# A hybrid HGRN2 and RWKV-7 layer: the front half of the RWKV stage issued as one stream across groups

**Trace summary.** One profiled execution on the slowest core, in us unless ns is written; L12 is line 12 of the kernel. 1 busy time (PEld: TensorE's weight loads), 2 busy tenths in 40 slices (PEclk: granted clock), 3 DMA queues, 4 the chain that ended last, 5 costly groups with the idle time before them and its releaser, 6 DMA issues.

```text
span 3414.7 us, 34345 instructions; the slowest of 8 cores (3395.0 to 3414.7 us)
## 1 busy us (share of the span) xinstructions
PE 1728.6 (51%) x13105; PEld 1047.5 (31%) x13105; DVE 1513.8 (44%) x3656; ACT 1169.4 (34%) x2907; POOL 84.8 (2%) x107
## 2 busy tenths in 40 slices
PE   0424445794433437783444447853434433356596
PEld 0213333341223334331233333321223322343343
DVE  0344544352455544453345553443345454534355
ACT  0444443213444443213444442114333444321212
POOL 0000000000000000000000000100000000000000
PEclk9756556996665567996665658986655555556898
DMA  8110021585300030893200033881320000222183
GB/s 168 25 25 1 1 32 43 88 129 122 50 1 1 1 50 26 115 156 75 43 1 1 1 50 62 129 161 38 64 70 1 1 1 1 48 44 60 23 133 71
DMA packets 128151, 179.91 MB, mean 53 GB/s; under 512 B 28305, under 2 KB 74129, under 8 KB 127858
## 3 DMA queue, kind: packets, MB, share of 16 engines
q0 software_dynamic: 83952, 133.25, 25.5%
q1 hardware_dynamic: 44034, 44.46, 4.3%
HBM read 295.53 MB, written 15.41 MB: 91 GB/s over the span
## 4 chain that ended last, share of the span: by engine, by line
PE 38%; DVE 26%; ACT 22%; DMA 9%; issue 3%; another core or an unknown queue 1%; DVEq 0%; POOL 0%; SPq 0%; ACTq 0%; POOLq 0%
PE ps L337 37%; DVE sb_scr L349 15%; ACT sb_scr L344 8%; ACT sb_scr L368 6%; DVE sb_scr L358 4%; ACT L344 2%; DMA y_p<-sb_scr 2%; DMA sb_ring<-w_in 2%; PE ps L340 2%; ACT sb_scr L346 2%; DMA sb_scr<-swk 2%; DVE sb_scr L353 2%; ACT sb_carry L344 1%; DVE sb_Hr L358 1%; DVE sb_scr L361 1%
## 5 line engine op out<-in xcount | busy, mean ns | idle before, releaser
L337 PE MATMUL ps<-sb_hT,sb_ring 128*128 128x512 bf16 (+3 forms) x4256 | 645.4, 312 | 155.4 <-ACT sb_scr L344 76.6
L337 PE MATMUL ps<-sb_scr 128*128 128x128 bf16 (+4 forms) x4888 | 506.5, 271 | 391.7 <-ACT sb_scr L368 299.6
L349 DVE TENSOR_TENSOR sb_scr<-sb_scr 64x128 bf16<-64x128 f32 (+13 forms) x1301 | 487.4, 384 | 442.2 <-ACT sb_scr L344 379.7
L337 PEld LDWEIGHTS ps<-sb_scr 128*128 128x128 bf16 (+3 forms) x4888 | 388.2, 138 | 484.6 <-ACT sb_scr L368 298.5
L337 PEld LDWEIGHTS ps<-sb_hT,sb_ring 128*128 128x128 bf16 x4256 | 355.9, 111 | 413.0 <-ACT sb_scr L344 78.8
L349 DVE TENSOR_TENSOR sb_scr<-sb_scr,ps 128x512 f32<-128x512 f32 (+2 forms) x434 | 290.6, 670 | 308.6 <-PE ps L337 172.4
L340 PE MATMUL ps<-sb_cst,sb_scr 128*128 128x128 bf16 (+3 forms) x816 | 96.2, 279 | 618.6 <-DVE sb_scr L358 305.8
L344 ACT ACTIVATE sb_scr<-ps 128x512 f32<-128x512 f32 (+2 forms) x297 | 155.5, 526 | 625.5 <-PE ps L337 623.4
L337 PE MATMUL ps<-sb_ring,sb_scr 128*128 128x512 bf16 (+1 forms) x1360 | 327.8, 395 | 31.8 <-DVE sb_scr L349 31.8
L368 ACT CAST sb_scr<-ps 128x512 bf16<-128x512 f32 (+1 forms) x407 | 215.3, 592 | 191.9 <-PE ps L337 191.5
L340 PEld LDWEIGHTS ps<-sb_cst,sb_scr 128*128 128x128 bf16 (+3 forms) x816 | 67.6, 132 | 652.3 <-DVE sb_scr L358 319.1
(11 more groups left out here) (74 smaller groups left out, 1356.2 us busy)
## 6 DMA issues: line engine op xcount, KB each, us to landing
sb_ring<-w_in POOLq DMA_DIRECT2D x20, 2048.0 KB, 22.3
sb_ring<-w_up POOLq DMA_DIRECT2D x32, 1024.0 KB, 14.3
sb_ring<-w_down POOLq DMA_DIRECT2D x32, 1024.0 KB, 9.9
sb_scr<-xp SPq DMA_DIRECT2D x32, 512.0 KB, 5.2
sb_ring<-w_out POOLq DMA_DIRECT2D x4, 2048.0 KB, 22.0
y_p<-sb_scr SPq DMA_DIRECT2D x16, 512.0 KB, 3.6
sb_ring<-w_in POOLq DMA_DIRECT2D x4, 1536.0 KB, 23.7
sb_ring<-w_a_out POOLq DMA_DIRECT2D x4, 1024.0 KB, 10.5
```

What stands on the lines that cost most here:

```text
L337: P.op("pe", lambda e: e.matmul(out, lhsT, rhs, start=start, stop=stop), r, w)
L349: P.op(eng, lambda e: e.tensor_tensor(out, a, b, op), r, w)
```

**Timings so far.**

| | before |
|---|---|
| time, median of 2 runs | 3431.22 us (3413.04 to 3449.39) |
| profiled execution, its own time | 3416.42 us |
| its span (slowest core) | 3414.7 us (cores 3395.0 to 3414.7) |
| TensorE busy | 1728.6 us (51%) |
| VectorE busy | 1513.8 us (44%) |
| ScalarE busy | 1169.4 us (34%) |
| chain that ended last | PE 38%, DVE 26%, ACT 22%, DMA 9% |

**Task.**

```python
def _layer(x, h_prev, ...):
  h = _rmsnorm(x, norm_mix_g)
  u = einsum('btd,dc->btc', h, w_in)            # D_MODEL 1024 -> 5888 columns
  o_a, s_a_new = _hgrn2_branch(u_a, ...)        # 4 heads, state 128x128
  o_b, s_b_new = _rwkv7_branch(u_b, u_b_prev, ...)   # 8 heads, state 64x64
  x = x + (gate_a * (o_a @ w_a_out) + gate_b * (o_b @ w_b_out)) @ w_out
  h2 = _rmsnorm(x, norm_mlp_g)
  x = x + square(relu(h2 @ w_up)) @ w_down

def _rwkv7_branch(...):
  xm = ub + (up - ub) * mu_shift                # up: the token before
  r, k, v, wd, ad, gd = columns of xm
  logw = -DECAY_SCALE * sigmoid(w_decay0 + tanh(wd) @ w_decay_up)
  a = sigmoid(a0 + ad @ w_aaa_up);  g = sigmoid(gd) @ w_gate_up
  kk = normalised (k * k_k);  k = k * (1 + (a - 1) * k_a)
  def step(S, xs):                              # over the tokens
    sk = einsum('bhij,bhj->bhi', S, kkt)
    S = S * wt - sk * (kkt * at) + vt * kt
    return S, einsum('bhij,bhj->bhi', S, rt)
  o = (group norm of y + bonus) * g
```

**Modification.** All H1 generators of a block are joined into one stream. Each item is tagged with its group and with whether the next piece is a projection (1) or something later (2). While H2 of group t is issued, one item of the stream is issued per step of H2, and the stream may go on to the end of H1 of group t+1 and through the projections of group t+2 (with the LoRA part behind the last of them, up to the first decay step). Ahead of the first H2 it goes through H1 of group 0 and the projections of group 1. Buffers are as before.

```diff
                 for jb in range(14):
-                    yield
+                    yield 1
                     pa = pst[6 + jb % 2]
...
             else:
-                _drain(H1(*work[0], 0))
+                def _h1_stream():
+                    for gi2, g2 in enumerate(work):
+                        for tag in H1(*g2, gi2 % 2):
+                            yield (gi2, 1 if tag == 1 else 2)
+                        yield (gi2, 3)
+                stream_ = _h1_stream()
+                last_ = {"it": None}
+
+                def _step():
+                    try:
+                        last_["it"] = next(stream_)
+                    except StopIteration:
+                        last_["it"] = None
+
+                def _allowed(t_):
+                    it = last_["it"]
+                    if it is None:
+                        return False
+                    return it[0] <= t_ + 1 or (it[0] == t_ + 2 and it[1] == 1)
+
+                _step()
+                while _allowed(-1):
+                    _step()
                 for gi_, g in enumerate(work):
-                    gens_ = [H2(*g, gi_ % 2)]
-                    if gi_ + 1 < len(work):
-                        gens_.append(H1(*work[gi_ + 1], (gi_ + 1) % 2))
-                    alive_ = [True] * len(gens_)
-                    while any(alive_):
-                        for k_ in range(len(gens_)):
-                            if alive_[k_]:
-                                try:
-                                    next(gens_[k_])
-                                except StopIteration:
-                                    alive_[k_] = False
+                    h2_ = H2(*g, gi_ % 2)
+                    alive_ = True
+                    while alive_ or _allowed(gi_):
+                        if alive_:
+                            try:
+                                next(h2_)
+                            except StopIteration:
+                                alive_ = False
+                        if _allowed(gi_):
+                            _step()
```

**Predicted.** No engine was taken as full; interleaved chains in in-order queues set the time. About +7 us in two periods gave +14 us a block, +42 us in three, less slack about +30: 3460 us, range 3405 to 3505.

**Outcome.** New time over old: 1.0091, so slower.

| | before | after |
|---|---|---|
| time, median | 3417.15 us (10 runs) | 3445.94 us (11 runs) |
| profiled execution, its span | 3414.7 us | 3445.6 us |
| TensorE, VectorE, ScalarE busy | 1728.6, 1513.8, 1169.4 us | 1715.7, 1517.6, 1170.1 us |

The ratio is 1.0091, with a 95% interval of 1.0065 to 1.0118: the changed kernel is slower by about 30 us. In some executions of either kernel a part of the chip showed a lower granted clock and the time was one or two per cent longer; the ratio leaves these out, the medians do not. (More runs were made of the kernel before; their median is 14 us under that of the two runs given at the top.)

The account below looks back on a forecast made before the run.

Parts of the forecast that it names:

- No engine is full; the pairing sets the time: RWKV stage, first three blocks: in-order queues and interleaved chains of two half-stages set the time; work unchanged, period 94.3 us.
- The state, 11.9 us alone, loses its cover: RWKV loop: the state part disappeared under four decay steps (28 us); losing that cover costs 12 us a period.
- Gram and decay steps nearly add up on VectorE: RWKV loop: the decay part now meets the gram, both want VectorE, hiding only about one and a half inversion levels.
- The inversion levels hidden under the decay steps and the projections no longer left over give back part: RWKV loop: moving three and a half levels with projections, not five, saves about 9 us; no leftover projections gives back 5.
- projections that stand beside the state and in the ending: RWKV loop: seven projections there cost an estimated 1.3 us each, 9 us more a period.
- The third turn loses its projections, the prologue gains them, even: RWKV stage: third period loses some 17 us of projections, prologue gains them with their LoRA step, 17.6 us: even.
- The sum: RWKV stage: about +7 us in two periods, +14 us a block, +42 us in three, about +30 after slack.
- slack in the queues: Deduction from the three blocks' total: some slack in the queues lowers +42 us to about +30.
- The other side: Rival, RWKV loop: gram fills decay waits, projections fill TensorE's state gaps; period 8 us shorter, 3380 us; no separate chance given.

**Why the prediction was right.**

The forecast was about 30 us more time, inside 2%; the time went from 3417.15 to 3445.94 us, ratio 1.0091 (1.0065 to 1.0118). The main cause is the new pairing in the RWKV stage: the state update, which had been hidden under the LoRA part and the decay steps, now stands beside projections and is exposed. Leaving the state out shortens a turn of the old loop (the H2 of one group, which is gram, inversion, state update and ending, with the pieces of the next H1s beside it, which are projections, LoRA part and decay steps) by 3.1 us and a turn of the new one by 17.3 us.

1. *No engine is full; the pairing sets the time.* Right. Busy times stayed within 1% (VectorE 1513.8 and 1517.6 us), and yet a turn of the loop with projections in it rose from 94.3 to 101.7 us. The Trainium skill's page "Perfetto Trace Analysis", section "Optimization Strategy", says that interleaving stretches in which different engines are contended may improve a kernel. The trace agrees only in part: interleaving paid for state and decay, and state and projections interleaved took 21.4 us, more than the 11.9 and 5.6 us that they take alone.

2. *The state, 11.9 us alone, loses its cover.* Right, and the main term, though the cover was not the decay steps alone. A decay step is a chain on VectorE and ScalarE (7.08 us), in which TensorE has one matmul; the second chunk's 64 matmuls and the few copies fit into its waits and cost 1.6 us there. The first chunk lay beside a projection and the LoRA part and cost 1.5 us. Beside six projections the state took 21.4 us, in a chain that was 51% matmuls: in each step a projection's eight matmuls, and then its three ScalarE instructions, stand in the same in-order queues as the state's next copy. That this order is what lengthens the chain is read from the chain; another order in the queues was not run. The loss of cover was put at 12 us a turn; the two runs without the state give 17.3 - 3.1 = 14.2.

3. *Gram and decay steps nearly add up on VectorE.* Right. From the first decay step to the second it took 10.4 us (379.35 to 389.75) instead of 7.08; the gram's VectorE instructions between them take 3.4. But this is not the loss: the gram had cost its time before as well, and holding the decay steps back until both grams were issued left the state's 21 us as they were (a turn of 98.3 us). A second inversion level then lay under the decay steps and gave 6.4 us back, but the gram ahead of them cost 6.5; the 3.3 us by which the turn got shorter came at its end, from which the LoRA part had moved beside the next gram.

4. *The inversion levels hidden under the decay steps and the projections no longer left over give back part.* Right: without the state the new order is 6.8 us a turn faster (84.4 against 91.2). The terms of the forecast beside the 12 us for the state are -9 and -5 for these two and +9 for projections that stand beside the state and in the ending, together -5. The last rests on an estimate of 1.3 us a projection; beside the state six of them added 9.5 us (21.4 - 11.9), 1.6 each. Measured, -6.8 for these and 14.2 for the state give the +7.4 of the turn; the forecast was +7, so the two misses nearly cancelled.

5. *The third turn loses its projections, the prologue gains them, even.* Nearly. The third turn fell by 20.1 us, forecast 17; prologue and first turn rose by 22.7, where 17.6 and 7 were forecast. With the run ahead kept for the prologue alone, and the old pairing behind it, prologue and first turn together took 3.2 us fewer than before and the kernel 3409.97 us, ratio 0.9944 (0.9919 to 0.997). So this part of the change is a small gain.

6. *The sum.* +14 us a block was forecast, cut to about 10 for "slack in the queues" without a row for it; measured +10.0 in the first block. No run shows slack of that kind: the third turn fell by 3.1 us more than forecast, and prologue with first turn rose by 1.9 less. The direction and the main term were reasoned; that the total agrees to a microsecond is luck. The predicted 3460 us lies 14 us above the time, which is the difference between the median that it started from (3431.22, two runs) and that of more runs (3417.15).

The other side, a turn shorter by 8 us because projections fill the gaps of the state, did not come: the projections filled no gaps there, they lengthened the chain from 11.9 to 21.4 us.

**What to carry to other kernels.**

When two half-stages are interleaved, ask of each pair which one's chain the other disappears under, and price the pair by the trace. A change of pairing gives up the old cover as well as gaining a new one. Here a short serial chain of small matmuls and copies hid well under a chain on other engines, and badly beside six groups of matmuls and their copies that were issued between its steps into the same in-order queues. Leaving a part out of both versions measures its exposed cost in each (here 3.1 and 17.3 us for the same instructions). Running ahead once, in the prologue, could be kept here without the new pairing, and was a small gain.

**What the runs showed of the hardware.**

The granted clock of TensorE in a turn fell from 0.59 to 0.52 of full, and the same matmuls were busy for 42.5 instead of 40.3 us. In the stretch of inversion with projections it was 0.73 before, behind a gram at 0.60, and 0.56 after, behind 37.8 us of gram and decay steps in which TensorE was busy for 11.3 us at 0.50, the lower level of 1.2 GHz. But the clock changed inside each of these stretches, and the levels of the inversion, two projections beside each, follow it a little: at a clock of 0.50 to 0.52 a level took 6.4 to 6.5 us, at 0.65 to 0.73 it took 5.8 to 6.3. Two levels of each kernel, after and then before:

```profile
421.20:427.02 5.82, 3.75 (x40) 3.31 (x40) 2.17 (x7) 3.72 (x11) 0.00 (x0) 0.71 0.00 0
427.02:433.45 6.43, 4.63 (x40) 4.10 (x40) 2.04 (x7) 3.69 (x11) 0.00 (x0) 0.50 0.00 0
```

```profile
361.03:367.52 6.49, 4.63 (x40) 4.10 (x40) 2.10 (x7) 3.71 (x12) 0.00 (x0) 0.52 0.01 3
367.52:373.30 5.78, 3.92 (x40) 3.49 (x40) 2.10 (x7) 3.68 (x11) 0.00 (x0) 0.65 0.00 0
```

So a level and the clock moved together by some tenths of a microsecond. The state had 0.59 alone and 0.50 beside the projections. How much the lower clock adds there and elsewhere in the turn was not isolated; TensorE's own busy time in the turn rose by 2.2 us, the turn by 7.4.
